# Two transformer blocks on one core: the compression of keys and values with blocks stationary and weights moving

### Which function is being tuned?

```python
def compress(k, pos, w1, b1, w2, b2):
    bsz, g, s, dh = k.shape
    ratio = CMP_BLOCK // CMP_STRIDE
    n_cmp = s // CMP_STRIDE - ratio + 1
    blocks = k.reshape(bsz, g, s // CMP_STRIDE, CMP_STRIDE, dh)
    win = jnp.concatenate([blocks[:, :, r:r + n_cmp] for r in range(ratio)], axis=3)
    win = (win + pos).reshape(bsz, g, n_cmp, CMP_BLOCK * dh)
    return jax.nn.gelu(win @ w1 + b1) @ w2 + b2
...
    kc_c = compress(kv(kc), cmp_pos[0], cmp_w1[0], cmp_b1[0], cmp_w2[0], cmp_b2[0])
    vc_c = compress(kv(vc), cmp_pos[1], cmp_w1[1], cmp_b1[1], cmp_w2[1], cmp_b2[1])
    o_cmp, p_cmp = cmp_attention(q, kc_c, vc_c)
```

### What was edited?

The roles of the two operands are exchanged. For keys and for values, 65 columns of A2 (31 blocks of group 0, one column between, 31 blocks of group 1, one more, and the first position column) are stationary and 256 columns of W1 move, so that the hidden sums come out with blocks on partitions. VectorE copies them to `hid`. A second product with the table `pick` (an identity for the 62 blocks, with the position row added to each) turns them back to hidden channels on partitions. These products lie between the two gate tiles, and ScalarE's GELU comes behind its sigmoid of the first gate tile instead of ahead of it, with `cmp_b1` alone as its bias.

```diff
@@ TensorE, mixer
                 for kv in range(2):
+                    for tp in range(CMP_PAIRS):
+                        last = pe.matmul(bank[3 + kv][0:65, 0:256],
+                                         A2[:, kv, :, :].rearrange("p g n -> p (g n)")[:, tp:tp + 8 * 64 + 1:8],
+                                         W1[:, kv, tp, :], start=(tp == 0), stop=(tp == CMP_PAIRS - 1))
+                    last.then_inc(hid_done, 1)
+                tile(n0 + M_GATES, HH, HL)
+                for kv in range(2):
+                    pe.wait_ge(hid_taken, 2 * l + kv + 1)
                     for m in range(2):
-                        b = bank[3 + 2 * kv + m]
-                        for tp in range(CMP_PAIRS):
-                            last = pe.matmul(b[:, 0:3 * NCMP].rearrange("p (g n) -> p g n", g=3),
-                                             W1[:, kv, tp, m * P:(m + 1) * P],
-                                             A2[:, kv, :, tp:tp + 8 * (NCMP - 1) + 1:8],
-                                             start=(tp == 0), stop=(tp == CMP_PAIRS - 1))
-                        last.then_inc(hid_done, 1)
-                tiles(n0 + M_GATES, 2, HH, HL)
+                        pe.matmul(bank[5 + kv][:, m * 64:m * 64 + 2 * NCMP], hid[:, kv, m * P:(m + 1) * P],
+                                  pick[0:65, :], start=True, stop=True).then_inc(hid_done, 1)
+                tile(n0 + M_GATES + 1, HH, HL)
@@ ScalarE, mixer
-                for kv in range(2):
-                    for m in range(2):
-                        j = 2 * kv + m
-                        act.wait_ge(bsum_ready, 4 * l + j + 1)
-                        act.activation(HG[:, kv, m, :], bank[3 + j][:, 0:2 * NCMP], ACT.Gelu_apprx_tanh,
-                                       bias=bsum[:, j:j + 1]).then_inc(gelu_ready, 1)
                 n = n0 + M_GATES
                 act.wait_ge(tile_done, n + 1)
                 take(act.activation(GT[:, :], bank[n % RING][0:3 * HEADS, :], ACT.Sigmoid), n)
+                for kv in range(2):
+                    act.wait_ge(hid_done, 6 * l + 2 * kv + 4)
+                    for m in range(2):
+                        act.activation(HG[:, kv, m, :], bank[5 + kv][:, m * 64:m * 64 + 2 * NCMP], ACT.Gelu_apprx_tanh,
+                                       bias=col("cmp_b1", 4 * l + 2 * kv + m)).then_inc(gelu_ready, 1)
@@ VectorE, mixer
-                for j in range(4):
-                    dve.wait_ge(hid_done, 4 * l + j + 1)
-                    dve.tensor_tensor(bsum[:, j:j + 1], bank[3 + j][:, 2 * NCMP:2 * NCMP + 1],
-                                      col("cmp_b1", 4 * l + j), ALU.add).then_inc(bsum_ready, 1)
+                for g in range(GROUPS):
+                    step(dve.tensor_scalar(pick[:, g * NCMP:(g + 1) * NCMP], cst[:, K_ID + 32 * g:K_ID + 32 * g + NCMP],
+                                           cst[:, K_ID + 64:K_ID + 65], None, ALU.add))
+                for kv in range(2):
+                    dve.wait_ge(hid_done, 6 * l + kv + 1)
+                    dve.tensor_copy(hid[:, kv, :], bank[3 + kv][0:65, 0:256]).then_inc(hid_taken, 1)
```

More of the change, by code:

```diff
@@ L304, in build @@
                 b2row = sb("b2row", [NCMP, HD], stack=s2)
-                bsum = sb("bsum", [P, 4], stack=s2)
+                hid = sb("hid", [65, 2, 256], stack=s2)
+                pick = sb("pick", [P, 2 * NCMP], stack=s2)
                 HG = sb("HG", [P, 2, 2, GROUPS * NCMP], stack=s2)
@@ L478, in build @@
         hid_done = sem("hidden_done")
-        bsum_ready = sem("bsum_ready")
+        hid_taken = sem("hidden_taken")
         gelu_ready = sem("gelu_ready")
```

### Where does the old version spend its time?

How to read it: one execution, slowest core, us unless ns; L and a number is a source line. 1 busy time by engine, 2 the same in 40 slices (tenths; PEclk the granted TensorE clock), 3 DMA queues, 4 the chain that set the end, 5 groups by cost and what they waited for, 6 DMA issues and landing times.

```text
span 2509.0 us, 29613 instructions
## 1 busy us (share of the span) xinstructions
PE 2336.9 (93%) x11014; PEld 1835.9 (73%) x11014; DVE 1389.2 (55%) x1920; ACT 1160.7 (46%) x1466; POOL 542.3 (22%) x230
## 2 busy tenths in 40 slices
PE   6999989899988999959999999999975999999998
PEld 5866758688867766638877887878853788877786
DVE  4277465501123377358888888888866771245332
ACT  3244342212223344257677767776744653233423
POOL 3111323434422211210000000000011344433242
PEclk9999999999989999979999999999986999999999
DMA  7211237723314211349999999999982223322232
GB/s 209 59 43 43 76 92 235 242 76 97 108 47 130 51 47 38 101 167 352 364 370 368 355 369 369 369 348 365 370 294 69 83 86 101 92 68 70 65 92 67
DMA packets 381090, 435.96 MB, mean 174 GB/s; under 512 B 12944, under 2 KB 287808, under 8 KB 380992
## 3 DMA queue, kind: packets, MB, share of 16 engines
q1 hardware_dynamic: 348772, 393.38, 46.8%
q10 hardware_dynamic: 29916, 32.88, 4.3%
q0 software_dynamic: 2304, 8.39, 0.8%
HBM read 410.50 MB, written 22.02 MB: 172 GB/s over the span
## 4 chain that ended last, share of the span: by engine, by line
PE 55%; issue 32%; DVE 7%; DMA 3%; ACT 3%; ACTq 1%; POOL 1%; SPq 0%; DVEq 0%; POOLq 0%
PE bank L779 19%; PE bank L783 10%; PE bank L965 5%; PE bank L1224 5%; PE bank L799 2%; DMA mod_raw<-in_w_mod_dram 2%; PE bank L865 2%; PE bank L940 2%; PE bank L1001 2%; PE bank L982 2%; DVE mod_sum L1916 1%; PE bank L829 1%; PE bank L1263 1%; PE bank L1247 1%; DVE rstd L1934 1%
## 5 line engine op out<-in xcount | busy, mean ns | idle before, releaser
L720 POOL TENSOR_TENSOR rest<-raw,head 128x1024 fp32r<-128x1024 f32 (+1 forms) x210 | 522.6, 2493 | 1117.1 <-ACT head L1362 1117.0
L2188 DVE TENSOR_TENSOR rest_m<-raw_m,head_m 128x2048 fp32r<-128x2048 f32 (+2 forms) x270 | 567.4, 2112 | 126.8 <-ACT head_m L1401 126.0
L1401 ACT ACTIVATE head_m<-raw_m 128x2048 fp32r<-128x2048 f32 (+2 forms) x270 | 477.4, 1775 | 200.3 <-DMA raw_m<-in_moe_wu_dram 72.0
L1362 ACT ACTIVATE head<-raw 128x1024 fp32r<-128x1024 f32 (+1 forms) x210 | 225.3, 1076 | 275.3 <-PE bank L783 236.9
L779 PE MATMUL bank<-HH,head 128*128 128x512 f32 x784 | 318.6, 406 | 4.0 <-ACT head L1362 4.0
L779 PE MATMUL bank<-HL,head 128*128 128x512 f32 x784 | 312.7, 399 | 0.0
L1095 PE MATMUL bank<-head_m,XH 128*128 128x512 f32 (+1 forms) x720 | 280.2, 389 | 4.4 <-DVE rest_m L2188 2.5
L1095 PE MATMUL bank<-head_m,XL 128*128 128x512 f32 (+1 forms) x720 | 271.7, 377 | 0.0
L1095 PE MATMUL bank<-rest_m,XH 128*128 128x512 f32 (+1 forms) x720 | 271.3, 377 | 0.0
L783 PE MATMUL bank<-HH,rest 128*128 128x512 f32 x784 | 198.8, 395 | 0.0
L779 PEld LDWEIGHTS bank<-HH,head 128*128 128x128 f32 x784 | 149.9, 191 | 43.2 <-ACT head L1362 4.5
(11 more groups left out here) (375 smaller groups left out, 3796.2 us busy)
## 6 DMA issues: line engine op xcount, KB each, us to landing
raw_m<-in_moe_wd_dram SPq DMA_DIRECT2D x75, 1024.0 KB, 8.4
raw_m<-in_moe_wg_dram SPq DMA_DIRECT2D x60, 1024.0 KB, 6.1
raw_m<-in_moe_wu_dram SPq DMA_DIRECT2D x60, 1024.0 KB, 7.9
raw<-in_w_in_dram SPq DMA_DIRECT2D x110, 512.0 KB, 3.9
raw_m<-in_moe_wg_dram SPq DMA_DIRECT2D x30, 768.0 KB, 6.2
raw_m<-in_moe_wu_dram SPq DMA_DIRECT2D x30, 768.0 KB, 5.1
raw<-in_w_o_dram SPq DMA_DIRECT2D x24, 512.0 KB, 4.0
mod_raw<-in_w_mod_dram ACTq DMA_DIRECT2D x12, 1024.0 KB, 6.5
```

The costliest lines, as they stand in the source:

```text
L720: pool.tensor_tensor(rest[slot][:, 0:kt, :], raw[slot][:, 0:kt, :], head[slot][:, 0:kt, :], ALU.subtract).then_inc(weights_split, 1)
L1362: act.activation(head[slot][:, 0:kt, :], raw[slot][:, 0:kt, :], ACT.Copy).then_inc(head_done, 1)
L1401: act.activation(head_m[slot][:, 0:width], raw_m[slot][:, 0:width], ACT.Copy).then_inc(gran_head, 1)
L2188: dve.tensor_tensor(rest_m[slot][:, 0:width], raw_m[slot][:, 0:width], head_m[slot][:, 0:width], ALU.subtract).then_inc(gran_split, 1)
```

### What were the times without the change?

| What | Value |
|---|---|
| median of 3 runs | 2512.21 us |
| the profiled execution: its own time, its span | 2510.85 us, 2509.0 us |
| TensorE busy | 2336.9 us (93%) |
| TensorE weight loads busy | 1835.9 us (73%) |
| VectorE busy | 1389.2 us (55%) |
| ScalarE busy | 1160.7 us (46%) |
| compression products, line 865, on the chain | 21.77 us in layer 0, 21.76 us in layer 1 |

### Faster or slower?

Change in run time: -0.61%.

The kernel took 2497.09 us (median of five runs, 2489.91 to 2498.93), the kernel before beside it 2508.54 us (2507.48 to 2516.76). The ratio, taken of the means, is 0.9939, with a 95% interval of 0.9917 to 0.9960: faster by 10 to 21 us. The profiled execution took 2497.09 us, with a span of 2495.3 us, 13.7 us shorter than the span before.

What follows compares the result with a forecast made beforehand. TensorE was taken to set the pace. Compression 6.9 to 8.2 us shorter a layer, less 1.3 us for added products, gave 5.5 to 6.9 us, 11 to 14 us in all: 2500.5 us, range 2494 to 2508.

Steps and rivals of the forecast that it cites:

- Where the gain comes from in time: Compression in both layers: TensorE runs without a gap, so its cost, about 43.5 us, is paid in full.
- The price of the old pass: Compression before: 0.170 us a pass, 93 columns streaming in about 0.08 us, the rest put down to loading 128 stationary columns.
- The price of the new pass: Compression after: 64 passes of 256 columns at 0.213 to 0.233 us, 13.6 to 14.9 us a layer.
- The price of the turn: Four small products added a layer: eight passes of 0.165 us, 1.3 us.
- The waits: Between the gate tiles: VectorE's copy fits into 5.6 us; ScalarE's 3.1 us with the moved GELU fits under the second tile.
- The danger named: Compression: strided load of 65 columns does not hide, 24.5 us, 4 us more a layer with the products, 2520 us; slower 0.04.
- a tile behind the compressed scores: Later TensorE work: such a tile took 5.25 instead of 3.73 us, so stretches may move a microsecond or two either way.

### Why was the prediction right in its direction and wrong about the cause?

**The main cause.** The compression got 7.12 us a layer shorter because TensorE no longer reads its moving operand 8 elements apart. Before, 128 passes a layer moved 93 such columns at 0.170 us a pass, 1.83 ns a column. After, 64 passes move 256 columns that lie side by side at 0.216 us, 0.84 ns a column. With the operands left as they were and only the copy reordered so that the moving columns lay side by side, the compression fell from 21.77 to 14.26 us and the kernel to 2492.66 us beside 2506.26 us, ratio 0.9951 (0.9931 to 0.9971), against 0.9939 (0.9917 to 0.9960) for the change. With the step of 8 put on the weights that now move, the compression rose to 29.54 us a layer. The exchange of roles as such brought nothing that these runs show: a layer takes 13.81 + 0.84 = 14.65 us with it, the product that turns the result included, and 14.26 us with the copy reordered instead.

The Trainium skill, page Advanced Engine Details and Errata, section SBUF Cachelines, says that SBUF, where this kernel keeps both operands, has lines of 16 bytes and that at least two accesses must hit a line, or a penalty is paid. The trace agrees as far as it goes: f32 elements 32 bytes apart moved at 1.80 to 1.83 ns a column, close ones at 0.83 (the attention's passes lengthen by 0.106 us for every 128 columns) to 0.84. No run here tries a step between 1 and 8, so the length of the line is not tested.

**Where the gain comes from in time: right.** The prediction said that TensorE runs without a gap through this stretch, so that what the compression costs is paid in full. It does so after as well, in both layers, and the two stretches got 2 x 7.12 = 14.2 us shorter, where the two spans differ by 13.7 us.

**The price of the old pass: wrong in its cause.** The prediction put 0.170 us down to the load of 128 stationary columns. Two of its steps failed. It let the 93 moving columns stream in about 0.08 us, by the 0.83 ns a column of attention products whose moving columns lie side by side; these lay 8 elements apart and took 1.83 ns each. And it found the load confirmed by the small product of line 881, whose 62 moving columns seemed to take as long, 0.66/4 = 0.165 us. The piece of 0.66 us followed a wait, and its first pass counts with its whole record of 0.32 us. In the kernel before, the four weight loads of that line show the distance:

```profile
96.87 0.52 PEld L881 LDWEIGHTS bank<-HG,W 128*128 128x128 f32 x4 [0.45 <-DVE GA L1979]
```

One such load record lasts 0.19 us, so three distances fill 0.52 - 0.19 = 0.33 us, 0.11 us each. A load of 128 close columns thus allows a pass every 0.11 us, and could not explain 0.170. Cutting the old moving columns from 93 to 62, still 8 elements apart, cut the pass to 0.114 us, 1.8 ns for each column that went; a pass bound by a load of 0.170 us would have stayed.

The page TensorE: Matmul & The Clock Gate of the Trainium skill, section LDWEIGHTS (loading the stationary operand), gives columns/1.2 ns for a load, whatever the number of rows; for 128 columns that is an estimated 107 ns. The trace agrees in size where the columns lie side by side: passes that load 128 such columns and move few came every 0.105 us with 65 rows (the product that turns the result) and every 0.11 us with 128. With a step of 8 it does not agree: with 128 columns loaded that way, a pass that moves 256 close columns took 0.240 us, where a load of 107 ns would have left it at the 0.216 us of 65 columns.

**The price of the new pass: right.** 0.213 to 0.233 us was forecast, 13.6 to 14.9 us a layer; it was 0.216 us and 13.81 us. The load of the 65 columns hides, as forecast, but with less room than it seemed: with 128 stationary columns, equally far apart, a pass took 0.240 us.

**The price of the turn, the second product, with `pick`: too high.** Eight passes at the misread 0.165 us made 1.3 us; they took 0.84 us. So the net was put at 5.5 to 6.9 us a layer instead of 7.12, and the sum at 11 to 14 us instead of 14.2. This is the term that the failed step mis-sized. The old pass itself entered the sum as measured, whatever its cause, so that the sum came near speaks in no way for the load.

**The waits: right.** The turn waited for nothing, and the GELUs behind the sigmoid were done four microseconds before they were read.

**The danger named: did not come.** A strided load of 65 columns that does not hide was put at 0.383 us a pass. It hid. That price rested on the load of 0.170 us, which the runs did not bear out.

**The time.** 2500.5 us was forecast, with 2494 to 2508 as the range, and the median was 2497.09 us, beside 2508.54 us for the kernel before. The ratio of the means puts the gain at 0.61%, which from 2508.54 us would be 2493.2 us, a little below the range. The forecast gave a tile behind the compressed scores a microsecond or two either way. The 2.7 us of one such tile at a higher granted clock (3.93 instead of 6.61 us) and a loss of 4.7 us behind it are not shown to come from the change, and their cause stays open; five runs of one kernel lay 9 us apart.

### What carries over to other kernels?

Before a pass of TensorE is put down to its weight load, divide its distance by its columns and look at the step between them: here the step of the moving operand cost 7.5 us a layer, and the change of roles brought nothing beyond taking it away. If one operand must be read apart, make it the stationary one and let enough close columns move that its load hides, or let the copy that writes it anyway put it in order (here the four copies became 2.9 us dearer). The distance of passes is read from many of them in a row, never from a short piece behind a wait.

### What did the runs show of the hardware?

- A step of 8 f32 elements slows moving columns from 0.83 to about 1.8 ns each: 0.170 us for 93, 0.114 us for 62, 0.462 us for 256.
- It slows loads as well: a record of 128 columns lasted 337 ns instead of 191, and a pass with such a load and 256 moving columns took 0.240 us, against 0.216 us with 65 such columns.
- With close columns on both sides and 128 stationary ones, 93 moving columns took 0.111 us a pass and 62 took 0.105 us; by the columns alone the difference would be 0.026 us. Here the load, or something else that does not grow with the columns, sets the distance.
